# One GpSimd subtraction per weight block instead of four, in a two-layer hybrid decoder step

### Which function is being tuned?

```python
for i in range(DEPTH):                       # DEPTH = 2, D_MODEL = 1024, D_FF = 2816
    h = rmsnorm(x, w['norm_mix'][i])
    y, ... = even_mixer(h, ...) if i % 2 == 0 else odd_mixer(h, ...)
    x = x + y
    h = rmsnorm(x, w['norm_ffn'][i])
    f = (jax.nn.silu(h @ w['ffn_w_gate'][i]) * (h @ w['ffn_w_up'][i])) @ w['ffn_w_down'][i]
    x = x + f
y = rmsnorm(x, w['final_norm'])
```

### What does the change do?

The loop that subtracts a block in pieces of two tiles (256 columns) goes; one instruction subtracts all `n` tiles at once. `n` is 8, and 6 for the third block of a feed-forward down product. The semaphore is raised once per block, as before. Nothing else is touched.

```diff
             s, d = plan.landed(phase, i, j)[0], plan.split_slot(phase, j)
             pool.wait_ge(hi_ready, plan.unit(phase, i, j) + 1)
-            for a in range(0, n, 2):
-                piece = slice(a * P, (a + 2) * P)
-                ins = nc.gpsimd.tensor_tensor(w_lo[:, d, piece], raw[:, s, piece], w_hi[:, d, piece].bitcast(F32),
-                                              ALU.subtract)
-            ins.then_inc(w_ready, 1)
+            nc.gpsimd.tensor_tensor(w_lo[:, d, 0:n * P], raw[:, s, 0:n * P], w_hi[:, d, 0:n * P].bitcast(F32),
+                                    ALU.subtract).then_inc(w_ready, 1)
```

### What does the profiler show before the change?

One profiled execution on the slowest core, in us unless ns is written; L12 is line 12 of the kernel. 1 busy time (PEld: TensorE's weight loads), 2 busy tenths in 40 slices (PEclk: granted clock), 3 DMA queues, 4 the chain that ended last, 5 costly groups with the idle time before them and its releaser, 6 DMA issues.

```text
span 2009.7 us, 34075 instructions
## 1 busy us (share of the span) xinstructions
PE 1908.4 (95%) x13527; PEld 1831.3 (91%) x13527; DVE 592.4 (29%) x876; ACT 615.1 (31%) x834; POOL 861.9 (43%) x1061
## 2 busy tenths in 40 slices
PE   6898999997999999998999999999997999999997
PEld 5898988886899999998999999999996999999996
DVE  2536363644211111003243244234233211111002
ACT  3625152423322222113333233323323322222112
POOL 2534344343544444446343343343343444444443
PEclk9999999998999999999999999999997999999998
DMA  5112121211122222223142143143141122222221
GB/s 141 43 36 72 40 74 42 64 43 44 57 83 83 83 83 79 80 85 107 43 122 88 54 121 100 42 127 105 31 133 55 58 79 83 83 83 79 86 79 55
DMA packets 254285, 153.21 MB, mean 76 GB/s; under 512 B 5136, under 2 KB 246549, under 8 KB 254240
## 3 DMA queue, kind: packets, MB, share of 16 engines
q1 hardware_dynamic: 239582, 139.81, 24.2%
q10 hardware_dynamic: 14658, 12.79, 1.9%
HBM read 138.23 MB, written 14.36 MB: 76 GB/s over the span
## 4 chain that ended last, share of the span: by engine, by line
PE 84%; DVE 7%; issue 3%; ACT 3%; POOL 1%; DMA 1%; ACTq 0%; DVEq 0%; SPq 0%; POOLq 0%
PE acc L440 60%; PE acc L461 8%; PE mx L812 7%; PE mx L1424 7%; PE mx L504 1%; DVE t L760 1%; DVE ca L1197 1%; DVE n_xf L563 1%; POOL w_lo L432 1%; PE mx L820 1%; DMA x_in<-in_x_sample 0%; POOL xn_lo L547 0%; DVE rk L761 0%; PE acc L1573 0%; DMA out<-y_out 0%
## 5 line engine op out<-in xcount | busy, mean ns | idle before, releaser
L432 POOL TENSOR_TENSOR w_lo<-raw,w_hi 128x256 fp32r<-128x256 f32 x932 | 713.1, 796 | 1021.9 <-ACT w_hi L424 1021.9
L440 PE MATMUL acc<-xn_hi,w_hi 128*128 128x288 f32 x2224 | 500.6, 307 | 2.7 <-POOL w_lo L432 1.4
L440 PE MATMUL acc<-xn_hi,w_lo 128*128 128x288 f32 x2224 | 480.7, 298 | 0.0
L440 PE MATMUL acc<-xn_lo,w_hi 128*128 128x288 f32 x2224 | 480.2, 298 | 0.0
L424 ACT ACTIVATE w_hi<-raw 128x1024 fp32r<-128x1024 f32 (+1 forms) x237 | 246.7, 1042 | 517.3 <-PE acc L440 516.7
L440 PEld LDWEIGHTS acc<-xn_hi,w_hi 128*128 128x128 f32 x2224 | 362.2, 191 | 14.3 <-issue 7.0
L440 PEld LDWEIGHTS acc<-xn_hi,w_lo 128*128 128x128 f32 x2224 | 362.4, 191 | 0.0
L440 PEld LDWEIGHTS acc<-xn_lo,w_hi 128*128 128x128 f32 x2224 | 362.3, 191 | 0.0
L577 DVE TENSOR_TENSOR x<-acc,x 128x576 f32<-128x576 f32 (+1 forms) x112 | 84.8, 757 | 369.8 <-PE acc L440 369.8
L669 DVE TENSOR_TENSOR f_h<-acc,f_g 128x576 f32<-128x576 f32 x44 | 33.3, 757 | 444.7 <-PE acc L440 444.7
L440 PE MATMUL acc<-h_hi,w_hi 128*128 128x288 f32 x704 | 151.1, 295 | 0.0
(11 more groups left out here) (320 smaller groups left out, 2298.5 us busy)
## 6 DMA issues: line engine op xcount, KB each, us to landing
raw<-in_odd_w_in SPq DMA_DIRECT2D x48, 512.0 KB, 4.8
raw<-in_ffn_w_gate SPq DMA_DIRECT2D x44, 512.0 KB, 3.7
raw<-in_ffn_w_up SPq DMA_DIRECT2D x44, 512.0 KB, 3.7
raw<-in_ffn_w_down SPq DMA_DIRECT2D x32, 512.0 KB, 3.7
raw<-in_even_w_in SPq DMA_DIRECT2D x29, 512.0 KB, 4.0
r_s<-in_state_ret SPq DMA_DIRECT2D x8, 1024.0 KB, 5.1
raw<-in_odd_w_out SPq DMA_DIRECT2D x16, 512.0 KB, 3.7
out<-r_s ACTq DMA_DIRECT2D x8, 1024.0 KB, 7.7
```

The costliest lines, as they stand in the source:

```text
L432: ins = nc.gpsimd.tensor_tensor(w_lo[:, d, piece], raw[:, s, piece], w_hi[:, d, piece].bitcast(F32), ALU.subtract)
L440: ins = nc.tensor.matmul(out[:, h, :], w, mv[:, h * HALF:(h + 1) * HALF], start=first and n == 0, stop=last and n == 2)
```

### How fast was the old version?

| | |
|---|---|
| median of 3 executions | 2012.3 us (2011.52 to 2015.54) |
| the profiled execution's own time | 2011.52 us |
| its span | 2009.7 us |
| PE busy | 1908.4 us (95%) |
| POOL busy | 861.9 us (43%), 1061 instructions |
| ACT busy | 615.1 us (31%) |
| DVE busy | 592.4 us (29%) |
| chain that ended last | PE 84%, DVE 7%, issue 3%, ACT 3%, POOL 1% |
| mean granted TensorE clock | 0.967 |

### What was expected?

TensorE, busy for 95% of the span and 84% of the chain, was taken to set the time. Savings of 1.1, 0.5 and 0.3 us sum to 1.9: 2012.3 - 1.9 = 2010.4 us, range 2006.5 to 2014.0.

### Did it help?

The kernel now needs 0.84% more time.

The changed kernel takes 2032.03 us (2028.01 to 2034.2) against 2013.92 us before: ratio 1.0084, 95% interval 1.0067 to 1.01. It is slower by 18 us by these medians and by 17 us by the ratio, clear of noise. The profiled executions have spans of 2009.7 and 2030.9 us.

A forecast was written before the change was run, and what follows sets the result against it.

The forecast's parts named there:

- That GpSimd has slack, and that its cheaper work turns into idle time: All 237 blocks: 0.38 us less each, some 90 us of GpSimd's time, nearly all of it becoming idle time.
- 2.40 was foretold: One GpSimd subtraction of 1024 columns: 0.18 us fixed plus 2.22, against 2.78 us for four pieces on the chain.
- three places on the chain: Subtractions before the sums of squares (489.47, 1541.78) and at the loop's start (518.69): 0.38 us saved each, 1.1 together.
- The sum of 1.9 us saved: Whole kernel: 1.1 us at three chain places, 0.5 at the fourth, 0.3 for the masks; 0.1% faster.
- the four places: Chain subtractions at 489.47, 518.69, 1541.78 (1.1 us saved together) and 935.96, in a normalization (0.5 us).
- The masks in the even heads: Masks behind the splits in the four even heads: may add a few tenths, counted as 0.3 us saved.
- The strongest other side: Four normalizations behind a split: long GpSimd instruction hinders VectorE, 1 to 1.5 us lost each, about 2017 us; over 0.2% slower: 0.08.

### Why was the prediction wrong?

**The main cause.** VectorE instructions that started while GpSimd subtracted ended only behind that GpSimd instruction. In pieces of 256 columns such a hold was about 0.6 us, in one instruction of 1024 columns up to 2.2 us: a copy of five columns took 0.73 us before and 2.35 us after, and 0.17 us where it met nothing. In the even heads TensorE waits for VectorE instructions that are held in this way. The copy is held in the second and third head, and the last step of a convolution in all four (mean 0.745 us before, 2.167 after). The scaling of k (1.09 to 1.91 us in the third head) is held in three of them, by the mask multiplications that GpSimd does right behind the subtraction. TensorE's waits for the copy went from 0.8 to 4.0 us in total, and for the scaling of k from 11.1 to 19.1. The 8 blocks whose subtraction runs there, of 237, merged alone made the kernel 12.2 us slower (1.0062), and left in pieces, with the other 229 merged, they brought it back to 1.0005 (0.999 to 1.0019). Instructions of half the length gave a third of the loss (5.8 us), and full-length ones begun only behind the first copy and behind the scaling of k took it from 1.0084 down to 1.0022.

**That GpSimd has slack, and that its cheaper work turns into idle time: right.** The merged instruction takes 2.42 us (2.40 was foretold), and three places on the chain went from about 2.8 to 2.4 us. GpSimd's busy time fell by 150 us, more than the 90 foretold.

**The sum of 1.9 us saved: the step that failed.** The prediction priced the change by GpSimd's own time alone and had no term for VectorE being held longer. What it counted as saved came: in the traces the normalization ahead of the first feed-forward block, with two of the four places, got 1.33 us shorter, the one into layer 1 0.72 and the one behind the retention heads 0.19, together 2.2 us against the 1.6 foretold for these places. The masks in the even heads brought no saving that can be seen: each of those heads got 3.2 to 3.8 us longer. Priced was what GpSimd waits for and who waits for GpSimd; VectorE's holds stand in neither list, since a hold is no semaphore wait but a longer busy time. The profile before showed them: a five-column copy of 0.73 us where its twin, with nothing running on GpSimd, took 0.17, and the low part of the feed-forward products at a mean of 932 ns where a step of the same size from PSUM took 757.

**The strongest other side: right in mechanism, wrong in place and size.** It said that a long GpSimd instruction hinders VectorE more than four short ones, but looked for it in the normalizations, at 1 to 1.5 us each, and gave it little weight. At the normalization into layer 1 the hold is there, as a low part of the activations took 2.83 us, yet that stretch got shorter and not longer. The bulk lies in the even heads, 14.39 us up to the feed-forward block in the trace, because there a short VectorE step stands right between two stretches of TensorE's work.

**Where the time of a hold goes.** Taken from the long matmul group ahead of each head (for the first head, from the kernel's start), the scaling of k ended 3.32, 3.95, 3.02 and 2.75 us later than before. That is 13.0 of the 14.4 us; the rest came behind it. So the loss is the delay of VectorE's steps itself. TensorE's busy time in this stretch also went from 466.12 to 474.60 us with the same matmuls (3175 and 3176), at a mean granted clock of 0.96 and 0.94, but the loss does not follow it. With the 8 blocks back in pieces the matmuls took 472.18 us at 0.94 and the stretch still only 521.69 us. With one of the two blocks of each head merged, the second, they took 466.47 us at 0.95 and the stretch 531.12 us. No run shows that the clock makes the loss larger.

**Where a hold costs nothing.** In the feed-forward stretches all 44 low parts were held, 2.32 us instead of 0.93, and both long stretches took the same time to within 0.4 us, because TensorE wants these results much later.

**In the retention heads.** The rotary steps follow each other on VectorE without a gap. In pieces each of four steps lost a piece (1.29, 1.18, 1.18 and 1.29 us in the fourth head, for steps of 0.76); merged, one step lost it all (2.96 us) and the others ran free, so that the last of them ended 6.68 us behind the first one's start instead of 6.40. But a step of 64 columns behind them went from a mean of 284 ns to 2124, and the step after it came 2.0 us later (9.93 us behind the first one's start instead of 7.91). Five of the seven distances from head to head grew by only 0.3 to 0.4 us (74.31 to 74.61, for one), the first by 4.35 and the sixth by 1.93.

**A read interface that two engines share.** The Trainium skill, "SBUF — State Buffer", section "Who interferes with whom", says that the second input of a VectorE instruction with two SBUF inputs comes through a read interface that it shares with GpSimd. Of VectorE's 2-port modes, which a copy can run in, it says: "Whoever issues first gets the shared pair for the whole instruction; the other **fully blocks** (not throttle)". The trace agrees: 2.35 us for a five-column copy that began 0.03 us behind a subtraction of 2.34 us. It also says that an instruction with at most one SBUF input, outside those modes, does not contend; here the addition of a PSUM result to `x` had a mean of 757 ns before and 758 after. For running the two engines together the same page of the Trainium skill, section "Summary: rules for kernel authors", advises to schedule "whichever is off the critical path".

**What stays open.** The stretch with the retention layer was 7.20 us longer in the trace of the changed kernel. The traces tie this to merged blocks in that layer: it took 644.2 to 645.6 us in all three kernels that merge them and 638.4 to 638.9 in the four that keep them in pieces of 256 columns. But with everything but the 8 blocks merged the timed kernel was only 1.0 us above the one before (interval -2 to +4 us), and its ten executions spread from 2012.46 to 2022.05 us. So how much of those 7 us lasts over many executions isn't settled, nor which wait in the retention heads carries them. Nor is it what the full-length subtractions moved behind the scaling of k still cost there: the four heads took 6.2 us more behind it.

### What carries over to other kernels?

The length of a GpSimd instruction is a price that VectorE pays: merging saves its fixed cost only where no VectorE instruction on the chain can meet it. Moving the long instruction can also move the GpSimd work behind it, and with it a hold. Before merging, look in the timeline for small VectorE instructions whose time is far over that of their twins, since they are held, and ask what waits behind them. Slack on an engine says nothing of what its running instruction blocks. So choose the piece by place: short beside a latency chain; beside a stretch that TensorE fills the long one cost nothing here, and gained at most 0.4 us.

### What did the hardware show that was not expected?

The fixed part of a GpSimd tensor_tensor is small: four pieces of 256 columns took 2.78 us and one of 1024 took 2.35 to 2.42 us, so three starts are worth about 0.4 us. One hold of one five-column copy cost four times that. And a held instruction ends when the GpSimd instruction ends plus at most its own work, whatever its size. Steps of 128x5, 128x64 and 128x576 that met the long subtraction near its start took 2.35, 2.37 and 2.96 us and ended 0.04, 0.09 and 0.61 us behind it. With GpSimd instructions back to back a hold could last over more than one: the scaling of k began inside a mask multiplication of 0.31 us and ended 0.6 us behind the next one, of 1.26 us.
